# A float32 hybrid layer stack: key norm by logarithm and exponential, scan work moved between engines, and an earlier combination of the last two experts

## The edit

The key norm becomes a floor at 1e-24 on the sum of squares (VectorE, out of the bank), a logarithm and an exponential with factor -0.5 (ScalarE) and one product; before, it was a square root, a maximum, a reciprocal and a product. The first product of the shift mix and the square of the decay move from VectorE to ScalarE; the gated input and the sum and product of the gate outputs move from GpSimd to VectorE. The second pair of key norms stands behind the first preparation. On TensorE the seven rate products stand between the levels of the first unit, the products of the two heads alternate, and the combination waits for the expert rows instead of for the end of the overflow stage.

```diff
@@ -702,7 +702,7 @@
                     mm.then_inc(m["down_done"], 1)
             pairs(pe, pair)
             pe_over(pe, l)
-            pe.wait_ge(over_end, l + 1)
+            pe.wait_ge(m["out_ready"], EXPERTS * (l + 1) - 1)
             for t in range(TT):
                 for q in range(2):
                     if q:
@@ -828,6 +828,7 @@
                             pe.wait_ge(o["dve_done"], O_DVE * k + O_HB + i - 3)
                         nc.tensor.matmul(bank[i % 4][:, :], over_oT[:, t * P:(t + 1) * P], over_ob[0:CAP, h, :],
                                          start=True, stop=True).then_inc(o["pe_done"], 1)
+                pe.wait_ge(o["dve_done"], O_DVE * k + O_DVE)
             pe.sem_inc(o["pe_done"], 1)
             further(pe, l, block_)
 
@@ -1242,23 +1243,11 @@
                 step(nc.gpsimd.tensor_tensor(g, rgg[:, ft, :], rgg[:, ft, :], ALU.mult))
                 step(nc.gpsimd.tensor_scalar(g, g, 0.044715, 1.0, ALU.mult, ALU.add))
                 nc.gpsimd.tensor_tensor(g, g, rgg[:, ft, :], ALU.mult).then_inc(gelu_in, 1)
-            for d in range(2):
-                for ft in range(FT):
-                    pool.wait_ge(gemm_out, G_RG[ft] + 2 * d + 2)
-                    ii = gates[:, d, ft, T:2 * T]
-                    nc.gpsimd.tensor_tensor(ii, ii, xc[:, ft, :], ALU.mult).then_inc(rg_in, 1)
             for ft in range(FT):
                 g = gtmp[:, ft, :]
                 pool.wait_ge(gelu_tanh, ft + 1)
                 step(nc.gpsimd.tensor_scalar(g, g, 0.5, 0.5, ALU.mult, ALU.add))
                 nc.gpsimd.tensor_tensor(rgg[:, ft, :], rgg[:, ft, :], g, ALU.mult).then_inc(gelu_ready, 1)
-            pool.wait_ge(gelu_ready, FT)
-            for ft in range(FT):
-                h0, h1 = gates[:, 0, ft, T:2 * T], gates[:, 1, ft, T:2 * T]
-                pool.wait_ge(rg_done, FT + ft + 1)
-                step(nc.gpsimd.tensor_tensor(h0, h0, h1, ALU.add))
-                nc.gpsimd.tensor_tensor(mixT[:, ft, :], h0, rgg[:, ft, :], ALU.mult).then_inc(rg_out, 1)
-
             def copy_values(ft):
                 nc.gpsimd.tensor_copy(vcur, vT[:, bass.ds(ft, 1), :].rearrange("p a b -> p (a b)")).then_inc(vcur_ready, 1)
...
@@ -1326,7 +1315,8 @@
                     if d:
                         act.wait_ge(rg_done, ft + 1)
                     step(nc.scalar.activation(q4[:, ft, :], r, ACT.Tanh, scale=sp8[:, c:c + 1]))
-                    nc.scalar.activation(r, r, ACT.Exp, scale=nsp8[:, c:c + 1]).then_inc(rg_exp, 1)
+                    step(nc.scalar.activation(r, r, ACT.Exp, scale=nsp8[:, c:c + 1]))
+                    nc.scalar.activation(vT[:, ft, :], r, ACT.Square).then_inc(rg_exp, 1)
 
             def gate_roots(d):
@@ -1355,8 +1345,10 @@
 
             def key_roots(fts):
                 for ft in fts:
-                    act.wait_ge(kk_ss, ft + 1)
-                    nc.scalar.activation(ksq[:, ft, :], bank[KKB[ft]][:, :], ACT.Sqrt).then_inc(kk_sq, 1)
+                    act.wait_ge(kk_max, ft + 1)
+                    step(nc.scalar.activation(ksq[:, ft, :], ksq[:, ft, :], ACT.Ln))
+                for ft in fts:
+                    nc.scalar.activation(ksq[:, ft, :], ksq[:, ft, :], ACT.Exp, scale=-0.5).then_inc(kk_sq, 1)
 
             def exp_factors(ft, d):
                 act.wait_ge(prep_ready, 2 * ft + d + 1)
@@ -1379,6 +1371,12 @@
                     act.wait_ge(pad_zero, 1)
                 if j >= 2:
                     act.wait_ge(pad_free, j - 1)
+                if f >= 8:
+                    m = f - 8
+                    if j == FT:
+                        act.wait_ge(c0_ready, 1)
+                    nc.scalar.activation(wag if m == 12 else (rT, kT, vT)[m // 4][:, m % 4, :], src, ACT.Copy,
+                                         scale=c0[:, m:m + 1])
                 nc.scalar.activation(pad[:, j % 2, :, 2:2 + SEQ], src.rearrange("p (s t) -> p s t", s=NSEQ),
                                      ACT.Copy).then_inc(gemm_out, 1)
                 j += 1
@@ -1406,18 +1404,15 @@
                 if i == 15:
                     act.wait_ge(rg_done, FT)
                     key_squares((0, 1))
-                if i == 16:
-                    key_roots((0, 1))
                 if i == 17:
                     key_squares((2, 3))
+                    key_roots((0, 1))
                 if i == 18:
                     rate_sigmoid(0)
+                if i == 19:
                     key_roots((2, 3))
-                if i == 19:
                     act.wait_ge(gelu_ready, FT)
                     exp_factors(0, 0)
-            for u in range(1, 8):
-                rate_sigmoid(u)
             e2 = E2.rearrange("p a b c -> p (a b c)")
 
             def turned_copies(ft, d):
...
@@ -1471,8 +1466,13 @@
                                              ACT.Copy).then_inc(t_copied, 1)
                     if last is not None and l == 1:
                         u_copy(*last, 1)
+                    if isinstance(ft, int) and ft == d == 0:
+                        rate_sigmoid(l)
                     if nxt is not None and l == 2:
                         exp_factors(*nxt)
+                if isinstance(ft, int) and ft == d == 0:
+                    rate_sigmoid(6)
+                    rate_sigmoid(7)
             unit_copies(0, 0, None, (0, 1))
             with act.Fori(0, FT - 1) as ft:
                 unit_copies(ft, 1, (ft, 0), (ft + 1, 0))
...
@@ -1512,7 +1512,7 @@
                     dve_hT(dve, 0, t - 1)
             dve_hT(dve, 0, TT - 1)
             step(nc.vector.tensor_tensor(c0, VB[:, B_MUL:B_MUL + 13], VB[:, B_MUR:B_MUR + 13], ALU.add))
-            step(nc.vector.tensor_scalar(c0, c0, -1.0, 1.0, ALU.mult, ALU.add))
+            nc.vector.tensor_scalar(c0, c0, -1.0, 1.0, ALU.mult, ALU.add).then_inc(c0_ready, 1)
             nc.vector.tensor_scalar(one_ka[:, :], VA[:, V_KA:V_KA + FT], -1.0, 1.0, ALU.mult, ALU.add)
...
@@ -1547,7 +1547,6 @@
                 dve.wait_ge(gemm_out, G_TILE[i] + 1)
                 row_ = pad[:, j % 2, :, :]
                 y = (wag if m == 12 else (rT, kT, vT)[m // 4][:, m % 4, :]).rearrange("p (s t) -> p s t", s=NSEQ)
-                step(nc.vector.tensor_scalar(y, row_[:, :, 2:2 + SEQ], c0[:, m:m + 1], None, ALU.mult))
                 step(nc.vector.scalar_tensor_tensor(y, row_[:, :, 1:1 + SEQ], VB[:, B_MUL + m:B_MUL + m + 1], y,
                                                     ALU.mult, ALU.add))
...
@@ -1559,11 +1558,12 @@
                                             ALU.mult).then_inc(kk_raw, 1)
 
             def key_norm(ft):
-                dve.wait_ge(kk_sq, (4, 4, 8, 8)[ft] - 1 + ft % 2)
-                v = ksq[:, ft, :]
-                step(nc.vector.tensor_scalar(v, v, 1e-12, None, ALU.max))
-                step(nc.vector.reciprocal(v, v))
-                nc.vector.tensor_tensor(kk[:, ft, :], kk[:, ft, :], v, ALU.mult).then_inc(kk_ready, 1)
+                dve.wait_ge(kk_sq, FT + ft + 1)
+                nc.vector.tensor_tensor(kk[:, ft, :], kk[:, ft, :], ksq[:, ft, :], ALU.mult).then_inc(kk_ready, 1)
+
+            def key_floor(ft):
+                dve.wait_ge(kk_ss, ft + 1)
+                nc.vector.tensor_scalar(ksq[:, ft, :], bank[KKB[ft]][:, :], 1e-24, None, ALU.max).then_inc(kk_max, 1)
 
             def decay_sums(u):
                 dve.wait_ge(gemm_out, G_W[u] + 1)
@@ -1579,15 +1579,14 @@
             def gate_inputs(d):
                 for ft in range(FT):
                     dve.wait_ge(rg_exp, d * FT + ft + 1)
-                    q, t1, aa = q4[:, ft, :], tmpB, gates[:, d, ft, 0:T]
-                    step(nc.vector.tensor_tensor(t1, aa, aa, ALU.mult))
-                    nc.vector.scalar_tensor_tensor(q, t1, 1.0, q, ALU.add, ALU.mult).then_inc(rg_q, 1)
+                    q = q4[:, ft, :]
+                    nc.vector.scalar_tensor_tensor(q, vT[:, ft, :], 1.0, q, ALU.add, ALU.mult).then_inc(rg_q, 1)
                     dve.wait_ge(rg_q, d * FT + ft + 1)
 
             def gate_scans(d):
                 for ft in range(FT):
                     q, aa, ii = q4[:, ft, :], gates[:, d, ft, 0:T], gates[:, d, ft, T:2 * T]
-                    dve.wait_ge(rg_in, d * FT + ft + 1)
+                    step(nc.vector.tensor_tensor(ii, ii, xc[:, ft, :], ALU.mult))
                     dve.wait_ge(rg_sqrt, d * FT + ft + 1)
                     step(nc.vector.tensor_tensor(q, q, ii, ALU.mult))
                     for s in range(NSEQ):
@@ -1648,6 +1647,13 @@
                                                        ALU.mult).then_inc(loop_step, 1)
                         dve.wait_ge(loop_step, LOOP_STEPS * ft + 9)
 
+            def gate_output(ft):
+                h0, h1 = gates[:, 0, ft, T:2 * T], gates[:, 1, ft, T:2 * T]
+                dve.wait_ge(rg_done, FT + ft + 1)
+                step(nc.vector.tensor_tensor(h0, h0, h1, ALU.add))
+                dve.wait_ge(gelu_ready, ft + 1)
```

(89 more changed lines are left out.)

## What the kernel has to compute

```python
def rglru(xc, wa, ba, wx, bx, lam):
    r = jax.nn.sigmoid(... xb, wa ... + ba)
    i = jax.nn.sigmoid(... xb, wx ... + bx)
    log_a = -RG_C * r * jax.nn.softplus(-lam.astype(f32))
    a = jnp.exp(log_a)
    b = jnp.sqrt(-jnp.expm1(2.0 * log_a)) * (i * xf)
    return lax.associative_scan(_lin_combine, (a, b), axis=1)[1]

def recurrent_mixer(h, w_in, ...):
    u = h @ w_in
    rg_x, rg_g, rw = jnp.split(u, [RG_WIDTH, 2 * RG_WIDTH], axis=-1)
    xc = depthwise_conv(rg_x, conv_w, conv_b)
    ...
    rg_out = (h_fwd + h_bwd) * jax.nn.gelu(rg_g.astype(f32))
    rw = centred_shift_mix(rw, mu_l, mu_r).astype(f32)   # u + mu_l * (prev - u) + mu_r * (nxt - u)
    r, k, v, wd, ad, gd = jnp.split(rw, ...)
    kk = heads(k * k_k)
    kk = kk / jnp.maximum(jnp.sqrt(jnp.sum(kk * kk, -1, keepdims=True)), 1e-12)
    ...
    y_f, k_f = direction(0, False)                       # a = sigmoid(a0 + ad @ a_up), wkv_scan over time
    y_b, k_b = direction(1, True)
    ...
    return jnp.concatenate([rg_out, rw_out], axis=-1) @ w_out

def hier_moe(x, ...):                                    # two experts of 32 for each token
    def expert_block(args):
        hb = jax.nn.silu(xb @ w_gate[e]) * (xb @ w_up[e])
        return hb @ w_down[e]
    ...
    y = jnp.zeros((T + 1, D), f32).at[row_tok].add(out)[:T]
```

## The kernel as it stood

| what | value |
|---|---|
| three runs | 2083.36, 2089.51, 2092.75 us; median 2089.51 us |
| profiled execution | 2086.02 us, span 2084.3 us |
| TensorE matmul busy | 1910.6 us (92%) |
| VectorE busy | 753.2 us (36%) |
| ScalarE busy | 428.6 us (21%) |
| GpSimd busy | 89.9 us (4%) |
| mean granted TensorE clock | 0.945 |

### Profiler output for the unedited kernel

The page is one execution under the profiler, slowest core; times in us unless marked ns, Lnnn a source line. Parts: engine busy times, 40 slices in busy tenths (PEclk is TensorE's granted clock), DMA queues, the critical chain, the costliest instruction groups (busy, mean ns, idle before and its releaser), DMA issues.

```text
span 2084.3 us, 23940 instructions
## 1 busy us (share of the span) xinstructions
PE 1910.6 (92%) x9416; PEld 979.9 (47%) x9416; DVE 753.2 (36%) x1269; ACT 428.6 (21%) x896; POOL 89.9 (4%) x120
## 2 busy tenths in 40 slices
PE   6998899999975979999999998978988999999998
PEld 3433688888852533333333334467643333333333
DVE  3189666666634241111111134566223111111114
ACT  3263222222220111111111112244111111111111
POOL 3350000000000000000000010000000000000001
PEclk9998899999986979999999998978788999999999
DMA  8000100000022149999999986210024999999997
GB/s 275 2 0 0 41 1 1 0 0 0 1 81 111 66 166 407 429 428 429 428 430 428 428 348 242 81 41 1 1 81 185 418 430 428 429 429 429 429 429 291
DMA packets 68219, 460.79 MB, mean 221 GB/s; under 512 B 18700, under 2 KB 19846, under 8 KB 43590
## 3 DMA queue, kind: packets, MB, share of 16 engines
q1 hardware_dynamic: 56118, 435.90, 50.5%
q10 hardware_dynamic: 9744, 15.77, 2.0%
q0 software_dynamic: 2304, 8.39, 1.2%
HBM read 442.21 MB, written 17.83 MB: 221 GB/s over the span
## 4 chain that ended last, share of the span: by engine, by line
PE 77%; DVE 13%; ACT 4%; issue 2%; DMA 2%; POOL 0%; SPq 0%; DVEq 0%; ACTq 0%; POOLq 0%
PE bank L673 19%; PE bank L699 10%; PE bank L647 10%; PE bank L1912 4%; PE bank L895 3%; PE bank L1804 3%; PE bank L1920 3%; PE bank L974 3%; PE bank L2005 3%; PE bank L655 2%; ACT hT L425 2%; PE bank L1943 2%; PE bank L1928 1%; DVE ring L1728 1%; PE bank L960 1%
## 5 line engine op out<-in xcount | busy, mean ns | idle before, releaser
L673 PE MATMUL bank<-ring,arena 128*64 128x512 f32 x2048 | 450.4, 592 | 1.6 <-DVE arena L505 1.6
L572 DVE TENSOR_TENSOR arena<-arena,bank 64x512 f32<-64x512 f32 x64 | 68.3, 1067 | 626.0 <-ACT arena L433 625.9
L673 PEld LDWEIGHTS bank<-ring,arena 128*64 128x64 f32 x2048 | 146.8, 137 | 293.4 <-issue 291.3
L647 PE MATMUL bank<-arena 128*64 128x512 f32 x1024 | 235.8, 603 | 7.3 <-DVE arena L572 4.9
L699 PE MATMUL bank<-ring,arena 128*64 128x512 f32 x1024 | 237.6, 606 | 0.9 <-ACT arena L437 0.9
L1804 PE MATMUL bank<-hT,ring 128*128 128x512 f32 x336 | 148.6, 602 | 1.6 <-DVE hT L286 1.3
L647 PEld LDWEIGHTS bank<-arena 128*64 128x64 f32 x1024 | 74.2, 139 | 156.4 <-issue 129.9
L699 PEld LDWEIGHTS bank<-ring,arena 128*64 128x64 f32 x1024 | 68.7, 138 | 124.4 <-issue 123.1
L433 ACT ACTIVATE arena<-bank 64x512 f32<-64x512 f32 x64 | 37.9, 592 | 401.1 <-PE bank L673 401.1
L505 DVE TENSOR_TENSOR arena<-bank,gffn 128x512 f32<-128x512 f32 x64 | 44.3, 692 | 188.8 <-PE bank L655 188.8
L1912 PE MATMUL bank<-ring 128*128 128x128 f32 x768 | 101.2, 284 | 4.8 <-DVE ring L1723 3.9
(11 more groups left out here) (322 smaller groups left out, 2017.8 us busy)
## 6 DMA issues: line engine op xcount, KB each, us to landing
ring<-in_moe_w_gate_dram SPq DMA_DIRECT2D x64, 2048.0 KB, 10.4
ring<-in_moe_w_up_dram SPq DMA_DIRECT2D x64, 2048.0 KB, 15.1
ring<-in_moe_w_down_dram SPq DMA_DIRECT2D x64, 2048.0 KB, 12.6
expert_rows<-arena ACTq DMA_DIRECT2D x120, 128.0 KB, 8.2
ring<-in_rec_w_in_dram SPq DMA_DIRECT2D x5, 2048.0 KB, 13.3
ring<-in_att_w_in_dram SPq DMA_DIRECT2D x3, 2048.0 KB, 7.9
ring<-in_rec_w_out_dram SPq DMA_DIRECT2D x2, 2048.0 KB, 10.6
ring<-in_att_w_out_dram SPq DMA_DIRECT2D x2, 2048.0 KB, 19.8
```

Of the source, the lines that this page charges most:

```text
L572: nc.vector.tensor_tensor(hb[0:CAP, par, :].rearrange("s (f p) -> s p f", f=4), sg[0:CAP, par, :].rearrange("s (p f) -> s p f", f=4), bank ...
L647: mm = nc.tensor.matmul(bank[2][h * CAP:(h + 1) * CAP, :], onehot[:, par, t, :], xm[:, t, h * 512:(h + 1) * 512], start=(t == 0), stop=(t ...
L673: mm = nc.tensor.matmul(bank[par][k * CAP:(k + 1) * CAP, :], xg[:, par, c, :], W[k][:, c * FF:(c + 1) * FF], start=(c == 0), stop=(c == KC ...
```

## On the chip

Run time went down by 1.2%.

| | before | changed |
|---|---|---|
| median of four runs | 2088.83 us (2083.36 to 2092.75) | 2063.18 us (2057.77 to 2071.74) |
| span of the profiled execution | 2084.3 us | 2055.5 us |
| mean granted TensorE clock | 0.945 | 0.957 |

The ratio is 0.9883 with a 95% interval of 0.9842 to 0.9924, so the change saves between 16 and 33 us. The time lies in the predicted range (2053 to 2080 us), 4 us from the predicted 2067 us. So their spans differ by 28.8 us, where the medians differ by 25.7 us.

The account below looks back on a forecast made before the run. The prediction took VectorE to bound the first stage, with TensorE as floor, and VectorE's masks to bound the scan products. Savings of 11 us (first stage), 6 (scan units) and 5 (combination) sum to 22: 2067 us, range 2053 to 2080 us.

Parts of the forecast that it names:

- The step of the prediction: Input projection of the recurrent layer: VectorE about 15 us lighter, TensorE's 16.5 us of waits as floor, 11 us saved.
- the sum for VectorE: First stage: VectorE loses 13.4, 7.0, 5.9 and 1.7 us, gains about 11 and 2 us, about 15 us lighter.
- The counterpart: First stage: ScalarE's latency takes some back, tanh, exponential and square taking 2 us per gate tile where VectorE took 1.4.
- The scan units: Recurrent layer's scan units: interleaved heads save 6 us, all from the second outputs in seven units.
- the products and the first outputs: Scan units: they win almost nothing, as the chain before the doubling levels goes over VectorE.
- the second outputs: Scan units: only these lie open, 1.83 us a unit; about 0.9 us less in seven units makes 6 us.
- The combination: Last two experts, 8.83 and 7.19 us: runs during the row fetch, saving 2 to 3 us per layer, 5 in all.
- The strongest way to the other side: First stage: ScalarE, with some 8 us more work, becomes the bound, and the scan units gain nothing: 2092 us.

## Review

### Why the time came out where it was forecast, and which steps were wrong

**The main cause: TensorE's waits in the first stage, 10.9 us.** The stage from the first product of the input projection to the first product of the scan is 192.1 us long before and 181.2 us after. TensorE waited 9.5 us for a bank that VectorE's backlog held (ScalarE's sigmoid, which empties it, waited 17.28 us for VectorE's decay scans, 5.96 us after the change) and 7.0 us for the first preparation. After the change it waits 4.0 and 3.3 us. These waits are 9.2 of the 10.9 us; about 1 us is TensorE's own work, done at a granted clock of 0.97 in place of 0.92 from 108 us to the end of the stage, and 0.5 us is the later start of the stage. The step of the prediction (11 us from a lighter VectorE, with TensorE as the floor and ScalarE's latency taking some back) held in size. The two waits stand one behind the other, and each part alone ends only one of them: with the new key norm alone the stage was 187.8 us long, and the bank wait stayed at 9.5 us; with everything else but the new key norm it was 189.2 us, and the last wait grew from 7.0 to 11.4 us. 4.3 and 2.9 us alone are 10.9 us together. With one part of the change put back, the stage was 3.3 us longer for GpSimd's products and 4.8 us for ScalarE's new passes. These lengths repeat well: three kernels that share the old first stage took 192.1, 192.1 and 192.0 us.

**What the sum for VectorE missed: GpSimd.** It counted the gate products and gate outputs as about 11 us that VectorE gains. But as they leave GpSimd, VectorE's own instructions become shorter: the sixteen gate scans take 12.8 in place of 18.7 us, the two shift products left 20.1 in place of 24.9 us. So VectorE became 25.0 us lighter and not 15 (108.55 and 83.52 us busy from 80 us to the first product of the scan; 1.4 us of this only moved behind it). With these products put back on GpSimd, VectorE is busy for only 2.0 us less, its scans take 17.8 us again, and the stage is 3.3 us longer. The counterpart was somewhat larger than thought, too: VectorE waits 13.6 in place of 6.9 us for ScalarE at the gates, 6.7 us more, where the prediction spoke of 0.6 us more for each of eight tiles, 4.8 us. So VectorE's 10 us beyond the forecast did not show in the stage; that its 11 us came out nearly to the tenth is partly luck, as the forecast does not say which waits of TensorE would remain. The Trainium skill states the rule behind the longer durations beside GpSimd, on the page SBUF — State Buffer, section "Who interferes with whom": a VectorE instruction with two on-chip inputs contends with a GpSimd instruction that reads that memory. The trace agrees: a pair of scans takes 1.27 us alone and 3.24 us beside GpSimd's products, in the kernel before at 145.94 us:

```profile
144.05 1.27 DVE L1597 TENSOR_TENSOR_SCAN ring<-ring,X 128x256 f32<-128x256 f32 x2
145.24 0.67 DVE L1592 TENSOR_TENSOR X<-X,ring 128x512 f32<-128x512 f32 x1
145.94 3.24 DVE L1597 TENSOR_TENSOR_SCAN ring<-ring,X 128x256 f32<-128x256 f32 x2
```

**The scan units: near in the sum, wrong in the place.** The prediction said that the products and the first outputs win almost nothing, and that the second outputs give 0.9 us in each of seven units, 6 us. The stretch became 4.2 us shorter (4.4 us with the new order of the heads alone), but its length is not steady: with the new order in place and other parts of the change put back it took 388.7, 389.3 and 391.5 us, where 391.0 us is the length before. What repeats is the time from unit to unit: 0.60 us less in each of units two to seven with the new order alone, 3.6 us in six, and 3.0 us in the changed kernel. But the second outputs, with their products on the state, take 1.92 us before (334.54 to 336.46) and 1.91 us after (323.17 to 325.08): nothing. The first outputs became shorter, 1.55 in place of 2.37 us, and TensorE waits longer behind them, 1.08 in place of 0.28 us: nothing either, as the prediction said. The gain is in the products, which the prediction counted as almost nothing. VectorE's masks over them ran in two pieces before and run in one now (VectorE in order of time, kernel before, then changed):

```profile
315.67 3.08 DVE L1696 TENSOR_TENSOR ring<-bank,chunkmask 128x512 f32<-128x512 f32 x5 [0.80 <-PE bank L1943]
319.49 1.89 DVE L1696 TENSOR_TENSOR ring<-bank,chunkmask 128x512 f32<-128x512 f32 x3 [0.74 <-PE bank L1943]
```

```profile
304.90 5.11 DVE L1710 TENSOR_TENSOR ring<-bank,chunkmask 128x512 f32<-128x512 f32 x8 [0.80 <-PE bank L1962]
```

The right-hand sides of the unit before stood in TensorE's queue after five of eight products and made VectorE wait 0.74 us; now six products stand ahead of them. From the first product to the turn of the masks it takes 6.33 in place of 6.92 us, and this 0.59 us is the 0.60 us by which a unit is shorter. The products themselves became shorter: TensorE is busy for 0.125 in place of 0.151 us for each (24.0 us for 192 and 24.2 us for 160 of them between 300 and 540 us). How much of the 0.60 us is this and how much the later place of the right-hand sides was not separated. The rate products, now between the levels of the first unit, won nothing there: it took 51.8 in place of 51.6 us.

**The combination: 2.3 us in place of 5, and little of it certain.** The prediction took the 8.83 and 7.19 us of the combination as work that now runs while rows are still fetched, as the chain of waits passes over the fetch. But TensorE itself is busy with the last experts nearly as long as the fetch takes; it waited for the empty stage only 3.75 us in the first layer and 2.05 us in the second. The 8.83 us were also a low clock (0.82 granted): the same products take 7.14 us (1.00 granted) in the changed kernel, where they follow the last expert at once, and the chain still goes through them (kernel before, then changed):

```profile
1252.58 8.83 PE L712 MATMUL bank<-arena,hT 64*128 64x512 f32 x32 [3.75 <-DVE small L787]
```

```profile
1228.67 0.46 PE L682 MATMUL bank<-ident,arena 64*128 64x64 f32 x4 [1.82 <-DVE arena L572]
1229.60 3.65 PE L699 MATMUL bank<-ring,arena 128*64 128x512 f32 x16 [0.47 <-ACT arena L437]
1233.19 7.14 PE L712 MATMUL bank<-arena,hT 64*128 64x512 f32 x32
1243.75 1.09 PE L240 MATMUL bank<-ident,arena 128*128 128x128 f32 x8 [3.42 <-DVE arena L233]
```

The first wait behind it grew from nothing to 3.42 us, since VectorE now adds and normalises while TensorE stands idle. What is left is 1.6 us up to the attention and 0.7 us in the second mixture; with the early combination alone it was 3.6 us and nothing. These are small against what the same code varies by: the first mixture took 528.4 to 530.2 us in the three kernels with the late combination and 525.5 to 528.5 us in the five with the early one, the second mixture 516.1 to 523.1 and 517.0 to 518.4 us. So a gain of 2 to 3 us in the first layer is likely, and none is shown in the second.

**What nobody touched: the attention, 11.1 us.** The spans of the two traces differ by 28.8 us, of which 17.7 us lie outside the attention: 10.9 us in the first stage, 4.2 in the scan units, 0.8 between them and the first mixture, 1.6 and 0.7 in the mixtures, less 0.5 us by which the work starts later. The rest is the attention, which was 283.8 in place of 294.9 us long and where the granted clock was higher. Windows of 50 us from 79 us behind its start (first figures: length, TensorE busy, its weight loads, VectorE, ScalarE, GpSimd; then granted clock), kernel before, changed kernel, and the kernel before with only the new order of the heads:

```profile
1350.00:1400.00 50.00, 38.91 (x210) 31.78 (x209) 32.83 (x70) 20.22 (x62) 0.00 (x0) 0.83 0.12 43
1400.00:1450.00 50.00, 41.92 (x265) 36.16 (x265) 33.07 (x92) 23.38 (x84) 0.00 (x0) 0.77 0.00 1
1450.00:1500.00 50.00, 44.79 (x175) 33.01 (x175) 15.19 (x41) 10.60 (x35) 0.00 (x0) 0.68 0.00 0
```

```profile
1333.00:1383.00 50.00, 39.21 (x227) 32.17 (x226) 34.94 (x76) 21.99 (x72) 0.00 (x0) 0.90 0.12 43
1383.00:1433.00 50.00, 40.81 (x272) 35.64 (x272) 35.55 (x98) 23.39 (x85) 0.00 (x0) 0.83 0.00 1
1433.00:1483.00 50.00, 43.10 (x174) 28.00 (x175) 14.07 (x34) 12.37 (x34) 0.00 (x0) 0.86 0.00 1
```

```profile
1344.00:1394.00 50.00, 38.69 (x228) 31.95 (x227) 35.94 (x79) 21.52 (x70) 0.00 (x0) 0.90 0.12 43
1394.00:1444.00 50.00, 40.89 (x275) 35.71 (x274) 35.45 (x98) 23.37 (x84) 0.00 (x0) 0.83 0.00 1
1444.00:1494.00 50.00, 43.61 (x175) 27.96 (x174) 13.19 (x31) 11.93 (x33) 0.00 (x0) 0.86 0.00 1
```

Averages such as 0.77 are made of stretches at the two levels, 1.2 and 2.4 GHz. In eight kernels with the same attention code it took 283.8, 283.9, 285.9, 286.3, 287.9, 288.4, 291.5 and 294.9 us. The shortest two are the changed kernel and one that differs from the kernel before only in the scan units, so neither the combination nor the first stage is needed for a short one. Each of these is one trace of one execution, and one kernel varies as much by itself: the one with only the new order of the heads ran for 2066.35 to 2087.36 us in ten executions, at mean granted clocks of 0.954 to 0.942, and its trace is of the shortest. Whether the change makes a short attention likelier was not settled. The measured 25.7 us (interval 16 to 33 us) are in keeping with 17.7 us alone as well as with some of the attention added. So the forecast of 22 us met the time with parts of 10.9, 4.2 and 2.3 us, where it had 11, 6 and 5. That it came within 4 us of the measured 25.7 us is partly luck: the parts that it named give 17.4 us in the traces, and the rest lies where it named nothing.

The strongest way to the other side, a first stage bound by ScalarE at 2092 us, did not come: ScalarE was busy for 38.24 of the 52.00 us from 108 to 160 us, as feared, but that cost TensorE one wait of 4.0 us, to which a scan of VectorE adds (ScalarE waits 3.11 us for it).

### What to carry to other kernels

Where an engine stands before two waits one behind the other, a part that ends only one is worth little alone, since the other grows (here 4.3 and 2.9 us alone, 10.9 us together): judge such parts together. When work moves between GpSimd and VectorE, look at the durations of the instructions that stay, next to the busy sums: an engine with more to do can be done earlier (VectorE, busy for 83.52 in place of 81.56 us, ended the stage 3.3 us earlier). And a wait on the chain of another engine is not the time by which an engine can start earlier; for that, read the idle time in its own queue.

### What the hardware showed that was not expected

- A pair of VectorE scans over 256 elements takes 1.27 us alone and 3.24 us beside GpSimd products; a shift product with two on-chip inputs takes 0.75 us alone and 1.63 us. GpSimd's own products take about 1.5 us for 512 elements, where VectorE needs 0.69 us.
- VectorE's reciprocal takes 3354 ns for 512 elements, a product 690 ns. Logarithm and exponential on ScalarE take about 620 ns each, but each pair of tiles also loads two tables of 1283 ns, in order of time in the changed kernel (ScalarE, start us, us):

```profile
197.51 1.28 ACT L1349 ACT_TABLE_LOAD   x1
198.80 1.29 ACT L1349 ACTIVATE ring<-ring 128x512 f32<-128x512 f32 x2
200.11 1.28 ACT L1351 ACT_TABLE_LOAD   x1
201.41 1.15 ACT L1351 ACTIVATE ring<-ring 128x512 f32<-128x512 f32 x2
```

The Trainium skill says on the page ScalarE: Activation LUTs, section "Table sets: the hidden batching unit", that a logarithm followed by an exponential needs one table load, as one set has both. Here the exponential got a load of its own; the measurement decides. The second load stands ahead of the exponential factors of the first preparation, for which VectorE waits 2.15 us: in ScalarE's queue the logarithms and exponentials of the second pair of key norms, from 197.51 to 202.46 us, still come before the first preparation. In all four kernels with the new key norm TensorE's last wait stayed at 2.8 or 3.3 us. Moving this work or taking the load away was not tried.
- The same attention code took 283.8 to 294.9 us in eight traces, with granted clocks between 0.68 and 1.00 in windows of 50 us of the two traces compared: 11 us, as much as the main effect of this change.
